# Key sums taken inside the key addition, and norm scalings shared by two engines, in a two-layer decoder trunk

**Profile.** How to read it: one execution, slowest core, us unless ns; L and a number is a source line. 1 busy time by engine, 2 the same in 40 slices (tenths; PEclk the granted TensorE clock), 3 DMA queues, 4 the chain that set the end, 5 groups by cost and what they waited for, 6 DMA issues and landing times.

```text
span 2148.3 us, 42139 instructions; the slowest of 8 cores (2133.7 to 2148.3 us)
## 1 busy us (share of the span) xinstructions
PE 1957.6 (91%) x12902; PEld 946.2 (44%) x13132; DVE 1035.3 (48%) x1870; ACT 845.5 (39%) x1277; POOL 688.1 (32%) x657
## 2 busy tenths in 40 slices
PE   1787898999999999999999898899999999999997
PEld 1233454444444444444443345444544444444443
DVE  2466765433255334343557876543325543333433
ACT  2555445566644111111245654556664411111110
POOL 1566300101024444444445540010102433334334
PEclk9898999999999999999999999999999999999999
DMA  9674650110034534434662035011003331313112
GB/s 174 178 91 76 89 102 4 38 40 2 2 79 109 89 58 77 64 68 76 109 123 67 24 53 106 2 41 40 2 2 79 89 59 20 60 20 58 22 69 89
DMA packets 40434, 136.94 MB, mean 64 GB/s; under 512 B 8356, under 2 KB 8484, under 8 KB 33060
## 3 DMA queue, kind: packets, MB, share of 16 engines
q0 software_dynamic: 21936, 85.11, 24.2%
q1 hardware_dynamic: 18292, 49.13, 7.3%
HBM read 202.00 MB, written 17.32 MB: 102 GB/s over the span
## 4 chain that ended last, share of the span: by engine, by line
PE 79%; issue 6%; DVE 5%; DMA 5%; POOL 2%; ACT 2%; DVEq 0%; another core or an unknown queue 0%; POOLq 0%; ACTq 0%; SPq 0%
PE PS L1016 20%; PE PS L1008 20%; PE PS L981 10%; PE PS L989 5%; PE PS L998 5%; PE PS L947 4%; PE PS L873 3%; PE PS L925 3%; PE PS L921 2%; PE PS L893 2%; DMA SB<-w_kvq 2%; DMA SB<-cs 2%; PE PS L860 1%; DVE SB L1234 1%; DVE SB L1222 1%
## 5 line engine op out<-in xcount | busy, mean ns | idle before, releaser
L1433 POOL TENSOR_TENSOR SB<-SB 128x512 f32<-128x512 f32 x320 | 407.5, 1274 | 1088.1 <-DVE SB L1353 1087.9
L1016 PE MATMUL PS<-SB 128*128 128x512 bf16 x2004 | 478.2, 379 | 4.4 <-DVE SB L1359 1.8
L1008 PE MATMUL PS<-SB 128*128 128x512 bf16 x2001 | 476.4, 379 | 2.8
L1116 ACT ACTIVATE SB<-PS 128x512 f32<-128x512 f32 x256 | 152.7, 597 | 672.8 <-PE PS L1008 672.8
L1103 ACT ACTIVATE SB<-PS 128x1024 bf16<-128x1024 f32 (+3 forms) x382 | 329.4, 914 | 163.7 <-PE PS L925 106.6
L1359 DVE SCALAR_TENSOR_TENSOR SB<-PS,SB 128x512 bf16<-128x512 f32 x256 | 176.9, 691 | 408.9 <-ACT SB L1116 408.9
L1016 PEld LDWEIGHTS PS<-SB 128*128 128x128 bf16 x2048 | 199.8, 98 | 244.5 <-issue 4.7
L1353 DVE TENSOR_TENSOR SB<-PS,SB 128x512 f32<-128x512 f32 x320 | 220.7, 690 | 173.2 <-PE PS L1016 110.4
L1008 PEld LDWEIGHTS PS<-SB 128*128 128x128 bf16 x2048 | 196.3, 98 | 229.2 <-issue 0.2
L981 PE MATMUL PS<-SB 128*128 128x512 bf16 x1002 | 238.3, 379 | 11.3 <-DVE SB L1343 4.8
L873 PE MATMUL PS<-SB 128*128 128x512 bf16 x793 | 215.3, 394 | 19.1 <-DVE SB L1222 7.7
(11 more groups left out here) (106 smaller groups left out, 1629.5 us busy)
## 6 DMA issues: line engine op xcount, KB each, us to landing
SB<-x SPq DMA_DIRECT2D x32, 512.0 KB, 6.9
SB<-w_up POOLq DMA_DIRECT2D x16, 1024.0 KB, 8.4
SB<-w_down POOLq DMA_DIRECT2D x16, 1024.0 KB, 8.4
SB<-w_ada POOLq DMA_DIRECT2D x24, 512.0 KB, 11.6
SB<-w_ada POOLq DMA_DIRECT2D x48, 256.0 KB, 4.3
SB<-w_kvq POOLq DMA_DIRECT2D x8, 1024.0 KB, 15.6
SB<-w_gate POOLq DMA_DIRECT2D x8, 1024.0 KB, 9.4
xsp<-SB SPq DMA_DIRECT2D x16, 512.0 KB, 3.4
```

The source lines that it names most:

```text
L1008: ins = e.matmul(ps(it.t.b, 512), w[:, k, fc:fc + 128], h[:, k], start=k == 0, stop=k == 7)
L1016: ins = e.matmul(ps(it.t.b, 512), u[:, f, it.tq * 128:(it.tq + 1) * 128], w[:, f], start=f == 0, stop=f == 7)
L1433: e.tensor_tensor(out=xh, in0=xh, in1=yt(it.n), op=ALU.add).then_inc(sem['xadd'], 1)
```

**Old kernel.**

| | before |
|---|---|
| median of 3 runs | 2154.31 us |
| the profiled execution | 2150.06 us |
| its span, slowest core | 2148.3 us (cores 2133.7 to 2148.3) |
| TensorE, VectorE, ScalarE, GpSimd busy in the span | 91%, 48%, 39%, 32% |
| layer 0, 120 to 180 us: TensorE, VectorE, ScalarE, GpSimd busy | 42.8, 36.9, 30.5, 41.8 us of 60 |
| layer 1, 1200 to 1260 us: the same | 55.7, 53.0, 34.2, 29.3 us of 60 |
| granted TensorE clock in these two stretches | 0.89, 1.00 |

**Computes.**

```python
def hybrid_layer(x, c, ...):                       # x: (8, 2048, 1024) f32
    h = adaln(rms_norm(x, g_mix), sh1, sc1)        # norm of each row of x, then scale and shift by channel
    proj = h @ w_in
    q_a, k_a, v_a, q_b, k_b, v_b, gate_a, gate_b = split(proj)
    q_b = rope(rms_norm(q_b), positions)           # the same for q_a, k_a, k_b
    k_b = rope(rms_norm(k_b), positions)
    ...                                            # sliding-window attention on q_a, k_a, v_a
    y_b = moba_attention(q_b, k_b, v_b) @ w_o_moba
    ...
def moba_attention(q, k, v):                       # blocks of 256 keys
    k_mean = mean(blocks(k), axis=tokens)          # selects the 3 best past blocks of each query
    gate = q @ k_mean
    ...
```

**Modification.** Three edits. The addition that writes a `kb` tile becomes two instructions of 256 rows each, which also accumulate their block sum, and the separate reduction and its semaphore `kmr` go. In norms that run beside q and k, GpSimd scales the first two of four row tiles (as four halves) and VectorE scales the other two whole. The plan takes two norm steps a tick at t = 13, 14, 26 and 27 in layer 0 and at t = 12 and 13 in layer 1, and several `ada` steps move by a tick or two.

```diff
--- before.py
+++ after.py
@@ -143,7 +143,6 @@
     def norm_steps(l, w, s, ring, beside=False):
         kw = dict(l=l, w=w, s=s)
         n0 = 2 * nxt('norm')
-        xn = 'xnp' if beside else 'xn'
         scaled = {}
 
         def square(tq):
@@ -153,7 +152,9 @@
             add('nrs', half=half, n=n0 + half, **kw)
 
         def scale(tq, part=None):
-            add('nxp' if beside else 'nxn', tq=tq, half=part, n=n0 * 2 + tq, free=state['xn_free'].get(tq // 2), **kw)
+
+            xn = 'xn' if part is None else 'xnp'
+            add('nxn' if part is None else 'nxp', tq=tq, half=part, n=n0 * 2 + tq, free=state['xn_free'].get(tq // 2), **kw)
             if part != 0:
                 scaled[tq] = (xn, nxt(xn) + 1)
 
@@ -191,15 +192,13 @@
             scale(1, 1)
             yield
             ts = turn(0)
-            scale(2, 0)
             yield
             out(0, 0, ts)
-            scale(2, 1)
+            scale(2)
             yield
             out(0, 1, ts)
-            scale(3, 0)
-            yield
-            scale(3, 1)
+            yield
+            scale(3)
             yield
             ts = turn(1)
             yield
@@ -328,8 +327,8 @@
                 n = base_qk + t - 3
                 tz = zr.take('qkd', n + 1)
                 add('qk3', n=n, t=tz, **{k: q[k] for k in ('l', 's', 'w', 'p')})
-                if q['w'] == 'kb':
-                    add('kmean', l=l, s=q['s'], p=q['p'], n=nxt('kmr'), qkd=n + 1)
+                if q['w'] == 'kb' and q['p'] == 3:
+                    add('kmean', l=l, s=q['s'], n=nxt('km'), qkd=n + 1)
             if t < NQ:
                 q = items[t]
                 n = base_qk + t
@@ -357,10 +356,10 @@
                 add('w_load', l=0, w={2: 'qb', 6: 'kva', 20: 'vb'}[t], free=('xnq', 1))
             if t in todo_norm:
                 pend = norm_steps(l, 1, todo_norm[t], tr, True)
-            steps(pend, 2 if l == 0 and 6 < t < 13 else 1)
+            steps(pend, 2 if l == 0 and (6 < t < 13 or t in (13, 14, 26, 27)) or l and t in (12, 13) else 1)
             if t == 46:
                 add('ones', free=state['xn_free'][1] if l else state['ada_last'])
-            if t in (10, 13, 15, 17, 18, 22, 26, 28, 30, 31, 35, 39, 40, 42, 43, 44, 45):
+            if t in (10, 13, 15, 16, 20, 24, 25, 27, 29, 33, 37, 38, 40, 41, 43, 44, 45):
                 next(ada, None)
             if t in (46, 48, 50, 52, 54):
                 v_tile(l, 0, (t - 46) // 2, tr)
@@ -644,7 +643,7 @@
 
 SEMS = (['full%d' % b for b in range(8)]
         + ['ss', 'vt', 'rstd', 'xn', 'xnp', 'hd', 'hda', 'ad', 'adx', 'adaf', 'sqq', 'rsq', 'xnq', 'tq', 'zs', 'qkd',
-           'km', 'kmr', 'vd0', 'vd', 'pexp', 'pmask', 'pv', 'accr', 'accd', 'atd', 'gcp', 'gbs', 'gbd', 'bt', 'tanh', 'mst', 'mx',
+           'km', 'vd0', 'vd', 'pexp', 'pmask', 'pv', 'accr', 'accd', 'atd', 'gcp', 'gbs', 'gbd', 'bt', 'tanh', 'mst', 'mx',
            'ytmp', 'xadd', 'sqd', 'ud', 'ini', 'inip', 'silu', 'esk', 'rop', 'sin', 'ones',
            'd_cb', 'd_cf', 'd_cin', 'd_vec', 'd_sink', 'd_pos', 'd_gst0', 'd_gst1', 'd_g', 'd_out', 'd_ada0_0', 'd_ada0_1', 'd_ada0_2', 'd_ada1_0',
            'd_ada1_1',
@@ -1231,18 +1230,21 @@
                     e.tensor_tensor(out=z, in0=z, in1=cs(it.s)[:, 1], op=ALU.mult).then_inc(sem['zs'], 1)
                     e.wait_ge(sem['zs'], it.n + 1)
                     e.wait_ge(sem['tq'], it.n + 1)
-                    e.tensor_tensor(out=qk_dest(it), in0=z, in1=t_, op=ALU.add).then_inc(sem['qkd'], 1)
+                    if it.w != 'kb':
+                        e.tensor_tensor(out=qk_dest(it), in0=z, in1=t_, op=ALU.add).then_inc(sem['qkd'], 1)
+                        continue
+
+                    if it.p == 0 and (it.s or it.l):
+                        e.wait_ge(sem['km'], 4 * it.l + it.s)
+                    for b in range(2):
+                        ts = slice(b * 256, b * 256 + 256)
+                        ins = e.scalar_tensor_tensor(out=qk_dest(it)[:, ts], in0=z[:, ts], scalar=1.0, in1=t_[:, ts], op0=ALU.mult,
+                                                     op1=ALU.add, accum_out=km[:, it.p, b:b + 1])
+                    ins.then_inc(sem['qkd'], 1)
                 elif it.k == 'kmean':
                     e.wait_ge(sem['qkd'], it.qkd)
                     if it.n == 0:
                         e.wait_ge(sem['ini'], 1)
-                    elif it.p == 0:
-                        e.wait_ge(sem['km'], it.n // 4)
-                    kk = kT[:, it.p, it.s * 512:(it.s + 1) * 512].rearrange('p (b t) -> p b t', t=256)
-                    e.tensor_reduce(out=km[:, it.p], in_=kk, axis=AX.X, op=ALU.add).then_inc(sem['kmr'], 1)
-                    if it.p < 3:
-                        continue
-                    e.wait_ge(sem['kmr'], it.n + 1)
                     nb = 2 if it.s < 3 else 1
                     for hf in range(2):
                         a = kmpad[hf * 64:(hf + 1) * 64]
```

**Predicted.** The prediction took TensorE as longest but unsaturated in the q/k stages, so only its waits count. Gains of 7 us in layer 0 and about 2.5 us in layer 1, less one, gave 2154.3 - 8.5, about 2146 us, range 2138 to 2154.

**Outcome.** The kernel now needs 0.6% less time.

The changed kernel takes 2141.20 us, the median of 3 runs (2139.13 to 2141.56), against 2154.31 us before: a ratio of 0.994 with a 95% interval of 0.9925 to 0.9955. The profiled execution took 2141.56 us; its slowest core spans 2139.8 us, and the mean of the eight cores fell from 2141.4 to 2127.7 us, with the granted clock at 0.986 to 0.991 (0.984 to 0.989 before). All times, ratios and means here leave out the executions in which a die ran at a lower granted clock and took some per cent longer.

What follows compares the result with a forecast made beforehand.

Steps and rivals of the forecast that it cites:

- The key sums: q/k stages: the 0.69 us key reduction, 16 a layer, goes, about 11 us of VectorE a layer.
- Layer 1: q/k stage, about 110 us: a third of TensorE's 7.6 us wait for VectorE goes, about 2.5 us.
- The second instruction: Key additions on VectorE: each becomes two instructions, the second costing about 0.15 us, 2.4 us a layer.
- Two norm steps a tick: Layer 0 slice starts: norm comes two ticks earlier, taking away most of TensorE's 7.3 us wait.
- doubled squares that hold ScalarE: ScalarE in the q/k stages: a cost of one us, taken off the summed gain.
- The shared scalings: Norms beside q/k: splitting scalings over GpSimd and VectorE takes about half of layer 0's 6.8 us wait.
- The other side: VectorE's queue: whole-row scalings wait, accumulating additions cost full ones, slices stall; about 2160 us; slower by over 0.2%: 0.12.

**Why the prediction was right in its total and wrong in its terms.**

**The cause.** The key sums make the kernel faster. Alone they measured 0.9953 (0.9931 to 0.9974) of the time before; the whole change measured 0.994 (0.9925 to 0.9955); the change without them 1.0007 (0.999 to 1.0023). In the mean of the eight cores, over four pairs of kernels that differ by the key sums alone, they take off 10.3, 6.9, 11.4 and 14.6 us, 10.8 us in the mean; the whole change takes off 15.4 us (2144.8 to 2129.4). While q and k are made, VectorE started the work of successive key tiles 2.92 us apart and the other tiles 2.13 us apart, at full granted clock in layer 1. Taking the sums inside the addition brings the key tiles to 2.22 us.

**The total.** The prediction said 2146 us, 8.5 us less; measured were 2141.2 us, 13.1 us less. The side and the range were right. In part this was luck, since two misses in layer 1 went against each other: the key sums were given too little gain there, and the doubled norm steps too little cost.

**Layer 1 was mis-sized, the step that failed.** The prediction took the stage as 110 us long; it is 140.5 us. It took the 7.6 us that TensorE's rows show as wait for VectorE and let a third of it go, 2.5 us. The stage became 5.2 us shorter on most cores, and with the key sums alone 7.0 us shorter. More than a third of the wait went. These are TensorE's waits on core 0 in layer 1's stage, before and with the key sums alone (total us, times, longest us):

```profile
PE PS L883 <- DVE SB L1222: 7.8, 11, 1.8
...
PE PS L883 <- DVE SB L1222: 3.4, 3, 1.8
```

And the idle time shows only a part of the gain. With the key sums alone, all of TensorE's idle time in this stage fell by 4.3 us in the mean of the cores and the stage by 6.8 us; in the whole change they fell by 2.5 and 5.5 us. Some matmul records are missing from a profile and the ends of the others are modelled: a matmul is recorded as 378 ns long in the mean while ten of them pass in a tile of 2.13 us, so time between them can hide in their length. The period of a tile, read from start to start, had the gain: 16 key tiles x 0.70 us = 11.2 us, an estimate of the most that a layer can gain. In the first slice of layer 1 the key tiles save 2.8 us with the key sums alone. The second slice, where the norm of slice 3 runs beside, gave only 0.7 us.

**The second instruction was priced about right, the saving not.** The prediction gave 0.15 us to the second half. The pair holds VectorE for 0.70 us from start to start, a whole addition for about 0.61 us, so the second half costs 0.09 us. What the prediction missed was the reduction's real price: it started 0.79 us after the addition that it reads, where an instruction that did not need that result started after 0.61 us. The saving was 0.70 us a tile, not 0.69 - 0.15 = 0.54 us.

**Two norm steps a tick: the wait was right, the cost too low.** The prediction expected them to take away most of 7.3 us of waiting at slice boundaries, inside a gain of 7 us in layer 0, and allowed one microsecond for doubled squares that hold ScalarE. The wait did shrink, to 2.9 us, and layer 0's stage is 8.1 us shorter in the mean. The plan's edits alone measured 0.9982 (0.9959 to 1.0005) and shortened layer 0's stage by only 1.0 us in the profiled execution: the wait for the last norm step fell to 0.8 us, but the moved conditioning steps had the rotary table's load issued about 10 us later, and up to 11.9 us of waiting for it came instead, beside 8.0 us of waiting for the conditioning weights in the mean. In four pairs of kernels that differ by the plan's edits alone, layer 0's stage is shorter with them by 1.0, 5.5, 5.7 and 7.7 us, 5.0 us in the mean, which is about what the prediction gave them.

In layer 1 the doubled ticks cost time in all four pairs, 1.7 to 3.8 us: 142.4 against 140.5 us alone, and 135.3 against 132.7 us in the changed kernel. ScalarE shows how, in the changed kernel on core 0 (start us, us, idle before it):

```profile
1140.99 1.05 ACT L1053 ACTIVATE SB<-SB 128x1024 bf16<-128x1024 f32 x1
...
1142.22 1.06 ACT L1053 ACTIVATE SB<-SB 128x1024 bf16<-128x1024 f32 x1
...
1143.54 0.19 POOL L1408 TENSOR_SCALAR SB<-SB 128x2 f32<-128x2 f32 x1 [5.25 <-ACT SB L1053]
...
1144.56 1.15 POOL L1427 TENSOR_TENSOR SB<-SB 128x512 f32<-128x512 bf16 x1
...
1144.68 0.38 PE L878 MATMUL PS<-SB 128*128 128x512 bf16 x1 [1.23 <-ACT SB L1079]
...
1145.71 3.11 POOL L1417 TENSOR_SCALAR SB<-SB 128x512 bf16<-128x512 f32 x2
1145.82 0.69 DVE L1234 TENSOR_TENSOR SB<-PS,SB 128x512 bf16<-128x512 f32 x1 [4.03 <-POOL SB L1427]
```

Two squares of about 1.05 us stand together ahead of ScalarE's next tile work. GpSimd waits 5.25 us for them before the root, with its cosine product (L1427) queued behind, so VectorE waits 4.03 us for that product and TensorE 1.23 us for ScalarE. One tile took 6.00 us on VectorE.

**The shared scalings were half credited.** They were to take half of 6.8 us of TensorE's waiting for GpSimd. Alone they measured 0.9993 (0.9973 to 1.0012). In the changed kernel that wait is 4.5 us, and 2.2 us of waiting for VectorE's scaling came beside it. Nor do they all cost 0.75 us in layer 0: on every core one or two of the six took 2.6 to 2.9 us. This is the changed kernel on core 0:

```profile
176.70 2.86 DVE L1198 TENSOR_SCALAR SB<-SB 128x1024 bf16<-128x1024 f32 x1
176.72 2.29 POOL L1427 TENSOR_TENSOR SB<-SB 128x512 f32<-128x512 bf16 x2
...
179.82 1.44 PE L859 MATMUL PS<-SB 128*128 128x128 bf16 x12 [1.92 <-DVE SB L1198]
```

The scaling lasts as long as two GpSimd products beside it and 0.55 us more, and TensorE waits 1.92 us for it before the norm's transposes. The Trainium skill, "SBUF — State Buffer", section "Who interferes with whom", says that `tensor_scalar` in its two-port mode and a GpSimd instruction lock each other out of a port pair that the two engines share, for a whole instruction. The trace does not record ports, but its times fit, with 2.86 us against 0.75 us; here the hold spans two GpSimd instructions in a row.

**The other side.** The rival of the prediction, the kernel slowed to 2160 us by VectorE's in-order queue standing still at the scalings, did not come to that. Its mechanism is real but small: in the changed kernel it is the 1.92 us above, and with the separate reduction kept beside the shared scalings and the ticks, layer 1's stage was 2.0 us longer than with the ticks alone. The accumulating halves did not cost as much as full additions.

**What stays open.** How layer 0's 8.1 us divide is known only roughly. By four pairs of kernels each, the ticks give 5.0 us, the key sums 2.2 us and the scalings 1.6 us in the mean, but the single pairs range from 1.8 us longer to 7.7 us shorter, and the cores of one execution differ by 5 to 17 us. Nor is it settled whether the ticks pay in the metric: without them the kernel measured 0.9937 (0.9912 to 0.9961), and with them 0.994. The mean of the cores was lower with them, 2129.4 against 2133.5 us over three executions each, and the slowest core stood further above that mean, 11 against 8 us. An order of the conditioning steps that leaves the rotary table where it was was not timed.

**What to carry to other kernels.**

Price an instruction on a pacing engine by the period of the work item, start to start, and compare that period between kinds of item: key tiles at 2.92 us beside others at 2.13 us named the culprit and its size, where TensorE's idle time fell by only 4.3 of the 6.8 us that the stage lost with the key sums alone. A reduction of what the same engine has just written costs its own time and the wait for that write; in this kernel the accumulating output took both away. Before norm steps or other side work are bunched, see what stands behind them in every in-order queue, the DMA issuer's included: here a conditioning step moved by two ticks had a table load issued about 10 us later. And read an edit's worth from several pairs of kernels: one pair gave the doubled norm steps 1.0 us in layer 0, the mean of four gave 5.0 us.

**What the runs showed of the hardware.**

- An accumulating operation on 128x256 shows as 0.42 us and a read of the accumulator of 0.08 us, but the next starts 0.35 us after the first. The pair took 0.70 us, one addition of 128x512 without accumulation about 0.61 us; how the 0.09 us divide between the split and the accumulation is not shown.
- A VectorE instruction that reads the result of the VectorE instruction before it started 0.79 us after that one (a reduction after an addition of 128x512), where one that did not need it started after about 0.61 us.
- A VectorE scaling of 128x1024 f32 to bf16 in SBUF took 0.75 us when it started 0.35 us ahead of a GpSimd product of 128x512, and the product took 1.42 us instead of 1.17 us. When the first of two products was recorded as starting from 0.05 us before to 0.01 us after it, the scaling took 2.79 to 2.86 us: until the end of both products and 0.55 us more. When the first product had started about 0.9 us earlier, the scaling came between the two and took 0.77 to 0.86 us.
